# A weight stream whose 8192-byte rows lie in memory as two pieces of 4096 bytes

## The chip, the cores and the metric

The kernel runs on all 8 cores of one Trainium2 chip, one launch, the same program on each core with that core's share of the tokens. Every core has its own copy of the inputs. The metric is device time in microseconds of the slowest core; the runs shown took 285.23, 286.19 and 286.20 us, and their median, 286.19 us, is the time before.

## The reference

One decoder layer (model width 1024, 256 tokens, batch 1, float32) with two sub-layers, each behind an RMS norm whose shift, scale and gate come from a conditioning vector `c`:

```python
mod = jax.nn.silu(c) @ w_ada[layer] + b_ada[layer]
sh_m, sc_m, gt_m, sh_f, sc_f, gt_f = jnp.split(mod[:, None, :], N_MOD, axis=-1)
h = rmsnorm(x, norm_mix_g[layer]) * (1 + sc_m) + sh_m
proj = h @ w_in[layer]
...
att = dsa_attention(qa, ka, va, qi, ki, wi)
ret = retention_group(qr, kr, vr, gr)
mixed = jnp.concatenate([att, ret.astype(att.dtype)], axis=-1) @ w_out[layer]
x = x + gt_m * mixed
h = rmsnorm(x, norm_ffn_g[layer]) * (1 + sc_f) + sh_f
x = x + gt_f * peer_ffn(h, w_pq[layer], sub_keys[layer], u_emb[layer], v_emb[layer])
```

The first sub-layer is sparse attention (an indexer keeps 64 keys for each query) beside chunked retention. The second, `peer_ffn`, scores 128 + 128 half keys for each of 8 heads, picks 16 of 16384 experts for each head and token, and adds up `gate * gelu(u_e . h) * v_e` over the chosen experts. A last RMS norm ends the layer. What matters here is that every weight matrix is read once by every core, and that the experts are rows of a table that only the scores can name.

## The kernel before, in words

Each core computes 32 of the 256 tokens and the keys and values of all of them. Almost everything that it reads passes through one ring of 14 SBUF slots, `ring`, each of 128 partitions x 2048 float32 (8192 bytes in each partition, 1 MiB in all).

**The stream.** The weights are cut on the host into 50 units of the shape of a slot (`UNIT = 2048`), in the order of `STREAM`: 4 units for each of two modulations, 2 for each of the eight input projections with three transposed modulations of 4 units (`modT`, used by VectorE) between them, 4 for the output projection, 4 + 4 for the expert queries (`pq 0`, `pq 1`) and 2 for the first half of the last gate. `pitched` (line 1106) pads every row of 2048 floats by 64 floats (`PITCH = UNIT + 64`, line 47), so that rows of 8192 bytes begin 8448 bytes apart in memory. SP, which does nothing else, issues one DMA for each unit:

```python
if n >= RING:
    sp.wait_ge(*used(n - RING))
if n >= AHEAD:
    sp.wait_ge(slot_loaded[(n - AHEAD) % RING], 16 * ((n - AHEAD) // RING + 1))
...
sp.dma_start(unit(n)[:], stream[n, :, 0:UNIT]).then_inc(slot_loaded[n % RING], 16)
```

So at most `AHEAD = 4` units are on their way, and a unit waits until its slot has been used. TensorE waits for `slot_loaded` in front of the first product with a unit (lines 757 and 768 for the modulations and the gate, 810 and 820 for the input projections, 989 for the output projection, 1019 for the expert queries) and counts `units_used` up behind the last.

**The gathers.** When the scores of the first group of four heads are known, VectorE names 8, then 8, then 16 experts for each partition (`eid`, line 667), and POOL issues 32 indirect DMAs (line 319) into the same ring. Each takes 128 rows of 8192 bytes, one for each partition, at random places of a table whose rows lie without a gap. Gather `j` waits for the names and for the slot of unit `50 + j - 14`. VectorE forms the dot products (line 715) and TensorE the weighted sums (line 1047). Behind the gathers POOL issues the second half of the gate's weights: three DMAs of 128 rows of 4096 bytes (line 327, `gate_whole`) and two of 128 rows of 2048 bytes, whose rows lie back to back. Then the gate is closed, the last norm computed and the result stored, 128 rows of 512 bytes from SP and as many from ScalarE.

DMA queues by their names in the trace: q1 is SP's (the stream, a table, the first half of the output), q0 POOL's (gathers, gate), q10 ScalarE's, q8 and q14 fetch instructions.

Of the kernel before, what the change touches and what calls it, by code (L numbers as in the profile page):

```python
# [23 lines left out]
P = 128  # L24
# [19 lines left out]


UNIT = 2048
PITCH = UNIT + 64
RING = 14
LHS_RING = 4
W_IN = ("qi", "ka", "qa", "va", "kr", "qr", "vr", "gr")  # L50
# [40 lines left out]
def build(nc, own_in, xT, stream, gate_whole, gate_halves, keys_in, rows_in, cols_in, kiwi_in, tables, experts, out):  # L91
    with ExitStack() as ctx:
# [3 lines left out]
        def sem(name):  # L96
            return ctx.enter_context(nc.semaphore(name))
# [92 lines left out]
        def unit(n):  # L190
            return ring[n % RING]
# [9 lines left out]
        def used(n):  # L201

            pe, count = USER[n] if n < N_UNITS else (True, PE_UNITS + n - N_UNITS + 1)
            return units_used if pe else mod_units_used, count
# [26 lines left out]
        slot_loaded = [sem(f"slot_loaded{s}") for s in range(RING)]  # L231
# [54 lines left out]
        @block.sync  # L286
        def _(sp):
            sp.dma_start(own[:], own_in).then_inc(own_loaded, 16)
            for n in range(N_UNITS):
# [4 lines that stand above are left out]
                    sp.wait_ge(slot_loaded[(n - AHEAD) % RING], 16 * ((n - AHEAD) // RING + 1))  # L294
                if n == FIRST_UNIT["in", "qi"]:
                    sp.dma_start(tab[:], tables).then_inc(tab_loaded, 16)
                sp.dma_start(unit(n)[:], stream[n, :, 0:UNIT]).then_inc(slot_loaded[n % RING], 16)  # L297
            sp.wait_ge(out_ready, 1)
            sp.dma_start(out[:, 0:P], wide_junk[:, 0:P]).then_inc(stored, 16)
            sp.wait_ge(stored, 32)  # L300
# [840 lines left out]
```

## Time and profile before

| | |
|---|---|
| median of 3 runs | 286.19 us |
| the profiled execution's own time | 284.69 us |
| its span, slowest core (core 1) | 282.6 us |
| spans of the 8 cores | 280.5 to 282.6 us |
| DMA: packets, bytes, mean rate of core 1 | 13424, 91.22 MB, 323 GB/s |
| TensorE matmul busy, VectorE busy | 60%, 48% |

The span runs from a core's first to its last instruction; the rest of the execution's own time, 2.1 us, lies around it. A packet is one record of a DMA engine: here a row of data, or one of the 4-byte completion records that each DMA has on each of its 16 engines. The share of a queue is the time that its packets took, as a share of 16 engines' time. "us to landing" counts from the issue of a DMA to the last of its data.

### The profile page before, as it was taken

The page shows a single profiled execution, that of the slowest core. Times are in us where ns is not written, and L with a number is a line of the kernel's source. Part 1 is how long each engine was busy: PE and PEld are TensorE (multiplying, and loading weights), DVE is VectorE, ACT ScalarE, POOL GpSimd, SP SyncE. Part 2 cuts the span into 40 slices and gives each one's busy share as a digit, 9 for nine tenths or more (in the row PEclk, how much of TensorE's full clock was granted, in tenths as well). Part 3 has the DMA queues.
Part 4 walks back from the last instruction along what each step waited for, and adds up shares of the span by engine and source line. Part 5 has one row for each costly group of instructions (what it writes and reads, how often), then busy time and mean ns, then how long its engine had stood idle before and what let it go on. Part 6 is the DMA issues. An engine that isn't in the chain of part 4 may idle for free.

```text
span 282.6 us, 3592 instructions; the slowest of 8 cores (280.5 to 282.6 us)
## 1 busy us (share of the span) xinstructions
PE 170.9 (60%) x1423; PEld 80.7 (29%) x1423; DVE 136.6 (48%) x354; ACT 38.1 (13%) x93; POOL 40.2 (14%) x47
## 2 busy tenths in 40 slices
PE   2893596997699999996367522417433343343353
PEld 2651164444343446554143101201000000000021
DVE  4023023059980698925020940899455445445532
ACT  2430040000100401024012001221000000000020
POOL 3000000000000000000000474207535234000000
PEclk9999577899689999999959655755555555555557
DMA  6999999999999999999999999999999999999960
GB/s 146 318 332 351 334 337 346 329 355 343 344 335 325 313 339 354 336 340 336 342 340 349 339 349 343 300 341 347 339 341 343 334 344 339 347 332 355 329 228 19
DMA packets 13424, 91.22 MB, mean 323 GB/s; under 512 B 1664, under 2 KB 2064, under 8 KB 2656
## 3 DMA queue, kind: packets, MB, share of 16 engines
q1 hardware_dynamic: 7632, 52.70, 54.7%
q0 software_dynamic: 5344, 36.00, 37.6%
q10 hardware_dynamic: 432, 2.29, 3.1%
q8 instruction: 11, 0.18, 0.3%
q14 instruction: 5, 0.04, 0.0%
HBM read 90.86 MB, written 0.13 MB: 322 GB/s over the span
## 4 chain that ended last, share of the span: by engine, by line
DMA 72%; PE 8%; another core or an unknown queue 7%; DVE 5%; issue 3%; POOL 2%; ACT 1%; SPq 1%; DVEq 0%
DMA ring<-stream 47%; DMA ring<-experts,eid 25%; POOL ring L319 2%; PE ps L1047 1%; PE ps L768 1%; PE ps L810 1%; PE ps L828 1%; DVE shared L715 1%; ACT shared L335 1%; PE ps L873 1%; PE ps L757 1%; SPq L297 1%; PE ps L1032 1%; PE ps L1019 0%
## 5 line engine op out<-in xcount | busy, mean ns | idle before, releaser
L1047 PE MATMUL ps<-ring,lhs 128*32 128x256 f32 x256 | 34.6, 631 | 59.9 <-DVE lhs L706 58.2
L319 POOL DMA_INDIRECT ring<-experts,eid x32 | 34.7, 1086 | 195.8 <-DVE eid L667 155.8
L820 PE MATMUL ps<-ring,h 128*128 128x512 f32 x128 | 60.1, 627 | 0.0
L715 DVE CUSTOM_DVE_ANT_0 shared<-ring,shared 128x1024 f32<-128x1024 f32 x32 | 39.2, 1226 | 39.4 <-DMA ring<-experts,eid 39.3
L820 PEld LDWEIGHTS ps<-ring,h 128*128 128x128 f32 x128 | 25.3, 202 | 31.0 <-issue 31.0
L1047 PEld LDWEIGHTS ps<-ring,lhs 128*32 128x32 f32 x256 | 7.6, 141 | 86.3 <-issue 86.3
L516 DVE CUSTOM_DVE_ANT_0 ring<-ring,c_row 128x1024 f32<-128x1024 f32 x24 | 27.7, 1222 | 0.0
L335 ACT ACTIVATE shared<-ps 128x512 f32<-128x512 f32 (+1 forms) x16 | 7.8, 516 | 72.0 <-PE ps L828 25.6
L432 ACT ACTIVATE gelus<-dots 128x1 f32<-128x1 f32 x32 | 6.5, 203 | 80.1 <-DVE dots L715 77.9
L757 PE MATMUL ps<-ring,c_col 128*32 128x256 f32 x128 | 10.9, 477 | 7.8 <-DMA ring<-stream 7.8
L1019 PE MATMUL ps<-ring,hfT 128*32 128x256 f32 x128 | 10.6, 471 | 5.2 <-DMA ring<-stream 5.2
L639 DVE MAX8 val<-shared 128x8 f32<-128x128 f32 x4 | 1.1, 285 | 21.9 <-ACT shared L335 21.9
L810 PE MATMUL ps<-ring,h 128*32 128x128 f32 x256 | 9.5, 294 | 2.6 <-issue 2.4
L828 PE MATMUL ps<-ident,shared 128*128 128x128 f32 x20 | 4.1, 337 | 11.3 <-ACT shared L335 8.7
L706 DVE TENSOR_SCALAR lhs<-same_token,gelus,pick_gate 128x32 f32<-128x32 f32 x32 | 9.5, 298 | 0.1
L810 PEld LDWEIGHTS ps<-ring,h 128*32 128x32 f32 x256 | 7.8, 118 | 4.1 <-issue 3.2
L757 PEld LDWEIGHTS ps<-ring,c_col 128*32 128x32 f32 x128 | 4.1, 127 | 14.1 <-DMA ring<-stream 11.5
L472 DVE RECIPROCAL rstd<-rstd 128x288 f32<-128x288 f32 x1 | 2.0, 1953 | 12.0 <-ACT rstd L352 12.0
L485 DVE SCALAR_TENSOR_TENSOR mix_scale<-ps,in_cols 128x8 f32<-128x8 f32 x1 | 0.2, 167 | 15.1 <-PE ps L828 15.1
L1019 PEld LDWEIGHTS ps<-ring,hfT 128*32 128x32 f32 x128 | 4.1, 125 | 11.0 <-DMA ring<-stream 8.2
L833 PE MATMUL ps<-ident,c_col 128*128 128x128 f32 x16 | 3.8, 429 | 5.5 <-DVE c_col L459 5.5
L768 PE MATMUL ps<-ring,c_col 128*32 128x256 f32 x64 | 6.8, 577 | 0.0
(205 smaller groups left out, 167.1 us busy)
## 6 DMA issues: line engine op xcount, KB each, us to landing
ring<-stream SPq DMA_DIRECT2D x50, 1024.0 KB, 12.5
ring<-gate_whole POOLq DMA_DIRECT2D x3, 512.0 KB, 35.8
h<-xT ACTq DMA_DIRECT2D x1, 1152.0 KB, 8.6
h<-keys_in ACTq DMA_DIRECT2D x1, 1024.0 KB, 11.9
ring<-experts,eid POOLq DMA_INDIRECT x32, 34.3
ring<-gate_halves POOLq DMA_DIRECT2D x2, 256.0 KB, 35.9
kiwi<-kiwi_in POOLq DMA_DIRECT2D x1, 288.0 KB, 10.7
tab<-tables SPq DMA_DIRECT2D x1, 192.0 KB, 10.1
```

Source lines behind the costliest of these rows:

```text
L319: pool.indirect_dma_start(out=unit(n)[:], out_offset=None, in_=experts, in_offset=bass.IndirectOffsetOnAxis(ap=eid[:, j:j + 1], axis=0)).t ...
L335: e.activation(to, source, ACT.Copy).then_inc(done, 1)
L516: last = e.tensor_tensor_reduce(w, w, c_row[:], 1.0, 0.0, ALU.mult, ALU.add, mod_col[:, i, k:k + 1])
L706: e.tensor_scalar(lhs[j % LHS_RING][:], same_token[:, 0:TO], gelus[:, j:j + 1], gates[:, j:j + 1], ALU.mult, ALU.mult).then_inc(lhs_ready, 1)
L715: e.tensor_tensor_reduce(u_prod, unit(n)[:, 0:D], h_spread, 1.0, 0.0, ALU.mult, ALU.add, dots[:, j:j + 1]).then_inc(dot_ready, 1)
L757: last = e.matmul(ps[quarter(dq), MOD[m], 0:DQ], c_col[:, k:k + 1].to_broadcast([P, TO]), unit(n)[:, first:first + DQ], start=(k == 0), st ...
L768: return e.matmul(ps[quarter(dq), MOD[GT_F], 0:DQ], c_col[:, k:k + 1].to_broadcast([P, TO]), w, **flags)
L810: last = e.matmul(ps[quarter(g), bank, 0:P], own(k), block_w[:, P * g:P * g + P], start=(k == 0), stop=(k == KC - 1))
L820: last = e.matmul(ps[:, banks[c], :], h[:, k, P * c:P * c + P], block_w, start=(k == 0), stop=(k == KC - 1))
L828: return e.transpose(ps[:, bank, at:at + P], source, ident[:])
L1019: last = e.matmul(ps[quarter(g), QRY[q], 0:2 * P], hfT[:, k % 2, TO * (k // 2):TO * (k // 2) + TO], unit(n)[:, first:first + 2 * P], start ...
L1047: last = e.matmul(ps[quarter(dq), EXPERTS, 0:DQ], lhs[j % LHS_RING][:], unit(n)[:, first:first + DQ], start=(j == 0), stop=(j == N_GATHERS ...
```

## The change

Each row of a unit is stored as two pieces of 1024 floats (4096 bytes), each padded by 64 floats, so that pieces begin 4352 bytes apart and rows 8704 bytes apart. The DMA of a unit now reads 128 x 2 pieces of 4096 bytes into the same 8192 bytes of each partition. Bytes read, their place in SBUF, the number of DMAs, every wait and everything else stay as they are.

```diff
 UNIT = 2048
-PITCH = UNIT + 64
+PIECES = 2
+PIECE = UNIT // PIECES
+PITCH = PIECE + 64
...
-                sp.dma_start(unit(n)[:], stream[n, :, 0:UNIT]).then_inc(slot_loaded[n % RING], 16)
+                sp.dma_start(unit(n)[:].rearrange("p (a w) -> p a w", a=PIECES), stream[n, :, :, 0:PIECE]).then_inc(slot_loaded[n % RING], 16)
...
-        return np.pad(w, [(0, 0)] * (w.ndim - 1) + [(0, PITCH - UNIT)])
+        return np.pad(w.reshape(-1, P, PIECES, PIECE), [(0, 0)] * 3 + [(0, PITCH - PIECE)])
```

## Rows read from the trace of the kernel before

**Rows 1.** The page: span, DMA share in 40 slices, the two large queues
```profile
span 282.6 us, 3592 instructions; the slowest of 8 cores (280.5 to 282.6 us)
...
DMA  6999999999999999999999999999999999999960
...
q1 hardware_dynamic: 7632, 52.70, 54.7%
q0 software_dynamic: 5344, 36.00, 37.6%
```
**Rows 2.** The page: the chain that ended last, by engine and line
```profile
DMA 72%; PE 8%; another core or an unknown queue 7%; DVE 5%; issue 3%; POOL 2%; ACT 1%; SPq 1%; DVEq 0%
DMA ring<-stream 47%; DMA ring<-experts,eid 25%; POOL ring L319 2%; PE ps L1047 1%; PE ps L768 1%; PE ps L810 1%; PE ps L828 1%; DVE shared L715 1%; ACT shared L335 1%; PE ps L873 1%; PE ps L757 1%; SPq L297 1%; PE ps L1032 1%; PE ps L1019 0%
```
**Rows 3.** Waits of SP's queue: us in total, times, longest us
```profile
SPq L294 <- DMA ring<-stream: 101.2, 36, 6.6
SPq L297 <- DMA ring<-stream: 32.2, 9, 9.5
...
SPq L297 <- PE ps L810: 0.8, 3, 0.4
```
**Rows 4.** Line 297: time of an issue, ns, and from issue to landing, us
```profile
L297 SPq DMA_DIRECT2D ring<-stream x50: 327/328/1085, 1.2 to 157.8; - x50
...
DMA to landing us min/median/max: 11.5/12.5/20.0
```
**Rows 5.** DMA, 42 to 130 us (queue: packets, MB, share of 16 engines)
```profile
DMA packets 4088, 29.82 MB, mean 339 GB/s; under 512 B 453, under 2 KB 453, under 8 KB 453
...
q1 hardware_dynamic: 4082, 29.73, 99.2%
```
**Rows 6.** DMA, 184 to 262 us
```profile
DMA packets 3662, 26.66 MB, mean 342 GB/s; under 512 B 409, under 2 KB 409, under 8 KB 409
...
q0 software_dynamic: 3660, 26.63, 99.3%
```
**Rows 7.** DMA, 281 to 282 us
```profile
DMA packets 288, 0.13 MB, mean 131 GB/s; under 512 B 32, under 2 KB 288, under 8 KB 288
...
q1 hardware_dynamic: 144, 0.07, 22.8%
```
**Rows 8.** DMA, 274 to 276 us
```profile
DMA packets 15, 0.05 MB, mean 23 GB/s; under 512 B 4, under 2 KB 4, under 8 KB 15
...
q0 software_dynamic: 15, 0.05, 5.6%
```
**Rows 9.** DMA, 268 to 272 us
```profile
DMA packets 335, 1.24 MB, mean 309 GB/s; under 512 B 37, under 2 KB 37, under 8 KB 331
...
q0 software_dynamic: 335, 1.24, 94.8%
```
**Rows 10.** DMA, 187 to 200 us
```profile
DMA packets 622, 4.50 MB, mean 346 GB/s; under 512 B 73, under 2 KB 73, under 8 KB 73
```
**Rows 11.** Busy us: PE, PEld, DVE, ACT, POOL, then PEclk, DMA share, GB/s
```profile
45.00:130.00 85.00, 77.90 (x497) 39.90 (x500) 52.95 (x119) 10.18 (x20) 0.00 (x0) 0.92 0.99 338
```
**Rows 12.** DMA, 164 to 172 us
```profile
q0 software_dynamic: 202, 1.52, 54.8%
q1 hardware_dynamic: 168, 1.20, 43.6%
```
**Rows 13.** Timeline of POOL, 150 to 200 us: start us, us, instruction
```profile
178.82 0.94 POOL L319 DMA_INDIRECT ring<-experts,eid  x1 [3.88 <-PE ps L768]
...
191.21 1.83 POOL L319 DMA_INDIRECT ring<-experts,eid  x1 [10.25 <-PE ps L1047]
```
**Rows 14.** The page: the gathers' issues, median us to landing
```profile
ring<-experts,eid POOLq DMA_INDIRECT x32, 34.3
```

## The prediction

> **What bounds the kernel now.** I read the page's slices and queues first: the DMA engines are busy from the second slice to the one before the last, and SP's queue and POOL's take 54.7% and 37.6% of all engine time [rows 1]. The chain that ended last says the same: 72% of the span is DMA, 47% the stream and 25% the gathers [rows 2]. Then I asked whether it is the engines or their supply. SP waits for earlier units to land (101.2 and 32.2 us) and hardly ever for a slot to be used (0.8 us) [rows 3], and with four units queued a unit lands 12.5 us after its issue [rows 4]. From 42 to 130 us q1's packets fill 99.2% of the engines' time [rows 5]; TensorE, though 77.9 us of 85 busy [rows 11], waits for units, not the other way round. From 184 to 262 us the gathers fill 99.3% [rows 6]. So the end moves by the time that is added to the engines' work for the stream, one for one, as long as nothing leaves them idle.
>
> That work is counted per row. Stream: 4082 - 453 completion records = 3629 rows of 8192 bytes in 0.992 x 88 us x 16 engines = 1396.7 us, **384.9 ns** a row [rows 5]. Gathers: 3251 rows in 0.993 x 78 x 16 = 1239.3 us, **381.2 ns** [rows 6]. Regular rows 8448 bytes apart and rows at random places cost nearly the same.
>
> **The change part by part.** It removes 128 packets of 8192 bytes from each of 50 units and adds 256 of 4096. On each of 16 engines that is 8 more packets a unit, **400 more** in all; bytes and completion records stay.
>
> *What a packet costs beside its bytes.* Two thin stretches show it. At the end 128 rows of 512 bytes take 0.228 x 16 us = 3.65 us, 28.5 ns each [rows 7]; from 274 to 276 us, where the engines are 5.6% busy, 11 packets of 4096 bytes take 1.79 us, 163 ns each [rows 8]. The difference over 3584 bytes is 0.0375 ns a byte, which leaves 28.5 - 19.2 = **9.3 ns** that don't go with the bytes (the first are stores, and both hold a few completion records, so this is rough). By the same line 8192 bytes would take 9.3 + 307 = 317 ns where nothing is in the way, and the stream's 384.9 ns are then 82% work and 18% waiting. I charge the 9.3 ns in the part in which the engine works and let it hide in the part in which it waits: 9.3 x 0.82 x 400 = **3.1 us**.
>
> *Bounds.* Above: the one busy stretch with 4096-byte packets, from 268 to 272 us. It has 294 of them and 4 of 8192; 0.948 x 64 = 60.7 us, less 4 x 0.381, is 201 ns each, 402.4 ns for 8192 bytes [rows 9]. Against 384.9 that is 17.5 ns x 400 = 7.0 us. These packets come from another queue, in smaller DMAs, from rows without a gap, and the stretch is nearly at the end of the work, so I take it as an end of the range. Below: 0, if waiting shrinks by what a packet adds; and beyond that a gain, if short packets lessen the waiting. The best long stretch bounds it: 346 GB/s [rows 10] against 339 [rows 5], 52.43 MB in 151.5 instead of 154.7 us, 3.2 us less. I take 3.1 because the 9.3 ns are the only row for the very thing that the change adds, and it lies between the two ends.
>
> The Trainium skill, "DMA: Bandwidth & Descriptors", section "Why small descriptors are slow", states a fixed cost of about 3 cycles for each packet inside the engine. At the page's 850 MHz that is 3.5 ns, and an estimate by it alone is 400 x 3.5 = 1.4 us instead of 3.1. The row shows more than the page, and I stay with the row.
>
> *SP's issue.* An issue takes 328 ns, 1085 at most [rows 4]. Should twice the packets double it, 0.66 us stand against some 3.1 us a unit, in a queue that waits most of the time [rows 3]; zero, hidden by the three units still on their way. If that cover were gone, 50 x 0.33 = 16 us would appear.
>
> *The overlap with the gathers.* From 164 to 172 us both queues have work and pass about packet for packet: 168 of q1 against 202 of q0 [rows 12]. With half the size and the same turns the stream would get a third of the bytes: its 1.20 MB would take 10.5 us instead of 8, so the gate's two units land up to 2.6 us later. Late next would be TensorE's opening of the gate (L768) and the two gathers behind it on POOL, one of which waits 3.88 us for it already [rows 13]. The gathers take over the engines' time in the meantime, and their queue is deep, 34.3 us to landing [rows 14]: POOL's next wait, 10.25 us [rows 13], left the engines full [rows 6]. I put zero; without that cover it would be 2.6 us.
>
> *Sum.* The profiled execution's own time is 284.7 us (span 282.6, 2.1 around it): + 3.1 = 287.8. The median of the runs is 1.5 us above that execution, so the forecast is 286.2 + 3.1 = **289.3 us**, 1.1% slower; this case's own range is 287.7 to 293.2. I call 0.5%, 1.4 us, what a measurement of this kernel can tell from no change.
>
> **Rivals.**
>
> *No change: the memory behind the engines sets the pace.* Engines spend 18% of a row waiting, at the same 381 to 385 ns for two quite different patterns, and the eight spans lie within 2.1 us of each other [rows 1]; a common limit would look like this. Then 9 ns more in a packet only shorten its waiting, and 286.2 stays (to 287.6 if half shows). Against it: the 4096-byte packets from 268 to 272 us, which took more, not the same [rows 9]. The Trainium skill, "HBM Reference", section "Specifications (TRN2)", has such a rule: the two cores of a memory domain share its bandwidth, about 358 GB/s for each when both stream. The 339 to 346 GB/s of the rows neither reach that nor stand far off, so the trace doesn't decide it. To this case belongs, with a small chance, that the change doesn't do what it says: if both pieces of a row still went as one packet, q1 would keep 7632 packets and the time would stay.
>
> *Faster: shorter pieces wait less.* If the waiting arises where many engines read long rows at once, pieces of 4096 bytes that begin 4352 bytes apart could spread better over the memory. There are 68 ns of waiting in a row to be won (384.9 - 317). It decides once two pieces together take less than 384.9 ns: at the pace of rows 10 they would take 377, and the time 286.2 - 3.2 = 283.0. For it speaks that random rows go slightly faster than regular ones; against it that this difference is 1%, and the same rows 9. The Trainium skill, "DMA: Bandwidth & Descriptors", section "iDMA fabric", gives 702 GB/s in total for two cores that both stream 4 KiB rows. An estimate by it, 351 GB/s, would save 5.3 us; no run here shows that rate over a long stretch.
>
> *Slower by the turns alone*: the 2.6 us of the overlap appear on top or instead, 288.8 us. It would need the gathers' backlog to run dry near 180 us; I count it within the slower case.
>
> **How the numbers follow.** Slower, 0.43: it has the one measured price, and the only busy 4096-byte rows. No change, 0.33, of which 0.03 for a change that isn't carried out. Faster, 0.24. The range from 283.0 to 291.5 takes in the gain at its bound, no change, and the slower case to + 5.3 us; I leave out about 0.09 on either side. Cases on both sides hold much of the chance, hence the own range above.
>
> **What would show it.** q1 with about 7632 + 6400 = 14032 packets. From 42 to 130 us still 99% full, with packet pairs of 392 ns and the rate near 333 GB/s; 385 means no change, 377 the gain, 402 the upper bound. The last stream unit and every later event some 3 us later than now, the stretch behind 184 us unchanged in length and rate. I would be wrong in the mechanism, whatever the time, if the DMA share fell below 0.98 in the stream (SP's issue or a limit on short packets), if SP's issues grew beyond 1 us, or if idle slices came between 175 and 190 us (the turns).

## The result, and the profile after

The changed kernel takes 290.6 us (median of 4 runs, 289.84 to 291.37) against 285.88 us in the same comparison: ratio 1.0168, 95% interval 1.0149 to 1.0188, so 4.8 us slower. The forecast was slower, 3.1 us more. The spans of the eight cores were 280.5 to 282.6 us and are 285.6 to 287.9 us. All times and ratios, here and below, are of undisturbed runs; two of the twelve runs of e3_pairs, over 1.5% above its fastest, are left out as slow.

The page of the changed kernel: span, DMA share and GB/s in 40 slices, all packets, the two large queues (packets, MB, share of 16 engines).

```profile
span 287.9 us, 3592 instructions; the slowest of 8 cores (285.6 to 287.9 us)
...
DMA  6999999999999999999999989999999999999980
GB/s 163 300 325 314 334 333 332 319 318 335 324 342 334 333 324 339 313 336 336 333 327 323 330 311 290 335 348 336 344 335 351 337 345 338 344 339 330 320 286 20
DMA packets 19824, 91.22 MB, mean 317 GB/s; under 512 B 1664, under 2 KB 2064, under 8 KB 15456
...
q1 hardware_dynamic: 14032, 52.70, 55.4%
q0 software_dynamic: 5344, 36.00, 36.8%
```

Against [rows 1]: q1 has 14032 packets instead of 7632, exactly 6400 more, for the same 52.70 MB, so the change does what it says. Its packets took 0.554 x 287.9 = 159.5 us of every engine instead of 0.547 x 282.6 = 154.6: **4.9 us more**, and the time rose by 4.8. These are two different cores, 3 and 1; over all eight, q1's packets take 159.8 us on the mean instead of 155.0, 4.8 more. q0's took 105.9 instead of 106.3. The engines are as full as before.

The DMA in the same stretch as [rows 5], 42 to 130 us, core 3:

```profile
DMA packets 7498, 28.96 MB, mean 329 GB/s; under 512 B 441, under 2 KB 441, under 8 KB 7493
...
q1 hardware_dynamic: 7493, 28.89, 99.0%
```

7493 - 441 = 7052 packets of 4096 bytes in 0.990 x 88 x 16 = 1393.9 us, 197.7 ns each, 395.3 ns for 8192 bytes. The same sum over each of the eight cores gives 394.1 to 398.8, mean **396.1 ns**, where the kernel before has 382.3 to 385.7, mean **385.0**. This sum ("ns a row" below, always from 42 to 130 us and as the mean of eight cores) is the yardstick of the experiments. 11.1 ns x 400 = 4.4 us.

It has a weakness: it adds up the records of packets, and where records overlap it counts some time twice (some runs below show shares of over 100%). So a second figure stands beside it, the **pace**: the 88 us x 16 = 1408 us divided by the rows, whatever the records say. It is 388.8 ns before and 398.7 after, 9.9 more, or 4.0 us over 400 packets.

SP's issues of a unit, ns, and from issue to landing, us, against [rows 4]:

```profile
L299 SPq DMA_DIRECT2D ring<-stream x50: 539/540/1095, 1.2 to 163.0; - x50
...
DMA to landing us min/median/max: 11.8/13.1/19.4
```

An issue takes 0.21 us longer; from 42 to 130 us, with the engines 99% full, they don't run dry for it. The page shows the slowest core, 3, and its chain of waits reads quite unlike [rows 2]:

```profile
PE 38%; DMA 36%; DVE 17%; issue 4%; POOL 2%; SPq 1%; ACT 1%; another core or an unknown queue 1%; DVEq 0%
DMA ring<-experts,eid 24%; PE ps L822 22%; DMA ring<-stream 11%; DVE ring L518 3%; PE ps L812 3%; PE ps L830 2%; PE ps L991 2%; PE ps L1021 2%; POOL ring L321 2%; PE ps L1049 1%; PE ps L770 1%; DVE shared L645 1%; PE ps L1008 1%; DVE idx L647 1%; SPq L299 1%
```

TensorE seems to have become the bound. On that core it ran at a lower granted clock than core 1 in [rows 11] (busy us of PE, PEld, DVE, ACT, POOL; granted clock, DMA share, GB/s; in two stretches):

```profile
42.00:130.00 88.00, 81.37 (x469) 40.37 (x466) 52.77 (x123) 7.31 (x16) 0.00 (x0) 0.78 0.99 329
160.00:176.00 16.00, 12.88 (x189) 6.51 (x181) 8.91 (x43) 3.02 (x7) 4.49 (x5) 0.81 0.93 312
```

But [rows 2] and [rows 11] are of core 1. The same core 3 in the kernel before has nearly the same chain, a clock of 0.86, and more busy time of TensorE:

```profile
by line: DMA ring<-experts,eid 23.8%; PE ps L820 20.8%; DMA ring<-stream 11.4%; another core or an unknown queue 6.9%; DVE ring L516 3.2%; issue 3.1%; PE ps L828 2.8%; PE ps L810 2.4%; PE ps L1019 1.6%; POOL ring L319 1.6%; PE ps L989 1.6%;
42.00:130.00 88.00, 83.20 (x492) 41.98 (x492) 53.10 (x124) 7.78 (x17) 0.00 (x0) 0.86 1.00 339
```

So most of the contrast lies between cores, not between kernels: with that chain core 3 took 281.7 us before, no more than the others.

In the changed kernel TensorE of core 3 is 81.4 us of 88 busy at 0.78 of full speed (a mix of its levels of 1.2 and 2.4 GHz), so its waits for a unit lie next to work of its own, and the chain follows that work. The DMA engines are 99% full all the same; only from 160 to 176 us does this core lose 7% of 16 us, 1.1 us, because the names of the experts come late: its first gather is issued at 170.4 us, those of six other cores at 162.9 to 164.2. The two lower rates of the page, 311 and 290 GB/s, lie around that stretch. Core 0 reaches 287.4 us with a chain of 47.8% stream and 24.6% gathers, as in the kernel before (47.8% and 24.5%). Whether TensorE carries any of the 4.8 us is tested below.

### The profile page after: what moved, and what is told of

Same layout as the page of the kernel before. It is cut to its first block, busy times and chain, and to the rows that moved or that the text cites. A ratio compares the mean times of both kernels' runs of the same rounds, so it can differ in the third digit from the quotient of the medians.

```text
span 287.9 us, 3592 instructions; the slowest of 8 cores (285.6 to 287.9 us)
## 1 busy us (share of the span) xinstructions
PE 185.9 (65%) x1423; PEld 87.1 (30%) x1423; DVE 136.5 (47%) x354; ACT 38.1 (13%) x93; POOL 40.6 (14%) x47
## 3 DMA queue, kind: packets, MB, share of 16 engines
q1 hardware_dynamic: 14032, 52.70, 55.4%
## 4 chain that ended last, share of the span: by engine, by line
PE 38%; DMA 36%; DVE 17%; issue 4%; POOL 2%; SPq 1%; ACT 1%; another core or an unknown queue 1%; DVEq 0%
DMA ring<-experts,eid 24%; PE ps L822 22%; DMA ring<-stream 11%; DVE ring L518 3%; PE ps L812 3%; PE ps L830 2%; PE ps L991 2%; PE ps L1021 2%; POOL ring L321 2%; PE ps L1049 1%; PE ps L770 1%; DVE shared L645 1%; PE ps L1008 1%; DVE idx L647 1%; SPq L299 1%
## 5 line engine op out<-in xcount | busy, mean ns | idle before, releaser
L822 PE MATMUL ps<-ring,h 128*128 128x512 f32 x128 | 70.6, 719 | 0.0
L822 PEld LDWEIGHTS ps<-ring,h 128*128 128x128 f32 x128 | 28.8, 230 | 37.2 <-issue 37.1
L759 PE MATMUL ps<-ring,c_col 128*32 128x256 f32 x128 | 10.7, 476 | 7.8 <-DMA ring<-stream 7.8
L812 PE MATMUL ps<-ring,h 128*32 128x128 f32 x256 | 10.4, 319 | 3.0 <-issue 3.0
L812 PEld LDWEIGHTS ps<-ring,h 128*32 128x32 f32 x256 | 8.8, 128 | 4.4 <-issue 4.0
L1021 PE MATMUL ps<-ring,hfT 128*32 128x256 f32 x128 | 9.4, 451 | 0.3 <-DMA ring<-stream 0.3
L784 PE MATMUL ps<-rows,ident 128*32 128x256 f32 x8 | 3.5, 485 | 6.0 <-issue 6.0
L770 PE MATMUL ps<-ring,c_col 128*32 128x256 f32 x64 | 6.4, 531 | 0.6 <-issue 0.6
L849 PE MATMUL ps<-shared,mean_w 128*128 128x288 f32 x16 | 5.7, 529 | 1.2 <-ACT shared L349 1.2
L502 DVE TENSOR_TENSOR shared<-ps,tab 128x512 f32<-128x512 f32 (+1 forms) x6 | 3.3, 557 | 6.6 <-PE ps L822 4.1
## 6 DMA issues: line engine op xcount, KB each, us to landing
tab<-tables SPq DMA_DIRECT2D x1, 192.0 KB, 10.3
```

The lines of the kernel that those rows point to most:

```text
L759: last = e.matmul(ps[quarter(dq), MOD[m], 0:DQ], c_col[:, k:k + 1].to_broadcast([P, TO]), unit(n)[:, first:first + DQ], start=(k == 0), st ...
L770: return e.matmul(ps[quarter(dq), MOD[GT_F], 0:DQ], c_col[:, k:k + 1].to_broadcast([P, TO]), w, **flags)
L812: last = e.matmul(ps[quarter(g), bank, 0:P], own(k), block_w[:, P * g:P * g + P], start=(k == 0), stop=(k == KC - 1))
L822: last = e.matmul(ps[:, banks[c], :], h[:, k, P * c:P * c + P], block_w, start=(k == 0), stop=(k == KC - 1))
L1021: last = e.matmul(ps[quarter(g), QRY[q], 0:2 * P], hfT[:, k % 2, TO * (k // 2):TO * (k // 2) + TO], unit(n)[:, first:first + 2 * P], start ...
```

## The experiments

Three theories. **A**: a packet costs its engine a fixed time, wherever its bytes lie, and nothing hides it. **B**: not the number of packets but the new spacing of rows makes the memory slower. **C**: TensorE, at a lower clock, has become the bound. Each group of experiments (e1 to e4, e5 to e7, e8 and e9) ran on one chip beside the kernel before, and a ratio is to that. The changed kernel itself did not run beside them, so a few tenths of a per cent between its 1.0168 and theirs can't be put down to the kernels.

**e1_four: twice the dose.**

```diff
-PIECES = 2
+PIECES = 4
```

> Four pieces of 2048 bytes, 2304 bytes apart: 512 packets a unit, 1200 more on each engine than before. Theory A (a packet costs a fixed time of its engine, whatever its place, and nothing hides it): 9.3 ns each gives 286 + 11.2 = 297 us, the 12.2 ns that the changed kernel seems to show (4.9 us over 400 packets) give 286 + 14.6 = 300.5 us; 8192 bytes of the stream take about 413 to 421 ns of engine time. Theory B (it is the new spacing of the rows that makes the memory slower, not their number): no proportion, 288 to 293 us, near the changed kernel's 290.6. Theory C (TensorE, at a lower clock in the changed kernel, has become the bound): about 290.6 us, since its work is the same.

Measured: 299.13 us, ratio 1.0431 (1.0381 to 1.048), some 12.3 us more. Core 5, 42 to 130 us:

```profile
DMA packets 13992, 27.87 MB, mean 317 GB/s; under 512 B 424, under 2 KB 424, under 8 KB 13986
...
q1 hardware_dynamic: 13986, 27.78, 101.6%
```

13562 packets of 2048 bytes in 1.016 x 1408 us are 105.5 ns each, 421.9 ns a row; the eight cores' mean is 422.0, 1 ns above A's window. So 385.0, 396.1, 422.0 for one, two and four pieces: 11.1 ns for the first packet added, and 12.3 ns as the mean of three. But the share above 100% says that records overlap here, and the pace tells more of the time: 388.8, 398.7, 415.8 ns, which is 9.9 ns for the first packet added and 9.0 as the mean of three. The whole time gives 12.3 us / 1200 = 10.3 ns. The price is about the same for each packet added. B's and C's 288 to 293 us are out as the whole cause.

**e2_nogap: the spacing alone, with whole rows.**

```diff
-PITCH = UNIT + 64
+PITCH = UNIT
```

> The kernel before with its rows of 8192 bytes back to back, 8192 instead of 8448 bytes apart; packets as before. Theory A: 285.2 to 286.6 us, the stream at 383 to 386 ns a row. Theory B: the spacing matters, so a change of over 1% to either side, and a stream row away from 384 ns.

Measured: 286.63 us, ratio 1.0004 (0.9981 to 1.0027); 387.0 ns a row, 1 ns above A's window, and a pace of 390.0. The gap between whole rows is worth 1 or 2 ns a row here and nothing that the time shows.

**e7_inner: the packets alone, with the rows' old spacing.** The gap of 256 bytes moves from behind a row to its middle; rows begin 8448 bytes apart as before.

```diff
-PITCH = PIECE + 64
+GAP = 64
+PITCH = UNIT + GAP
...
+                             bass.AP(stream.tensor, n * P * PITCH, [[PITCH, P], [PIECE + GAP, PIECES], [1, PIECE]]))
...
+        first, second = w[..., 0:PIECE], w[..., PIECE:UNIT]
+        return np.concatenate([first, np.zeros_like(w[..., 0:GAP]), second], axis=-1)
```

> Two packets of 4096 bytes a row, but rows 8448 bytes apart as in the kernel before: the gap of 256 bytes lies between the two halves of a row instead of behind it. Theory A: the packets alone cost it, 290 to 291.3 us and 394 to 398 ns for 8192 bytes. Theory B: rows 8704 bytes apart are what costs, so 285.3 to 286.7 us and 384 ns.

Measured: 289.7 us, ratio 1.0132 (1.0104 to 1.016). Core 2, 42 to 130 us:

```profile
DMA packets 7559, 29.21 MB, mean 332 GB/s; under 512 B 444, under 2 KB 444, under 8 KB 7553
...
q1 hardware_dynamic: 7553, 29.12, 99.7%
```

7109 packets in 0.997 x 1408 us are 394.9 ns a row, the eight cores' mean 397.2, the pace 397.4. With the old spacing of rows 1.3% of the 1.7% is there, and 8.6 of the 9.9 ns of the pace. What the last 0.4% is, which e4_far lacks too, is not shown.

**e4_far: the same packets far apart.** All first halves of a unit lie ahead of all second halves.

```diff
-stream[n, :, :, 0:PIECE])
+stream[n, :, :, 0:PIECE].rearrange("a p w -> p a w"))
...
-w.reshape(-1, P, PIECES, PIECE)
+w.reshape(-1, P, PIECES, PIECE).transpose(0, 2, 1, 3)
```

> 4096-byte pieces as in the changed kernel, but with all first halves of a unit ahead of all second halves: the two pieces of a row lie 557056 bytes apart, neighbouring rows 4352. Theory A: as the changed kernel, 290 to 291.3 us, 8192 bytes at 394 to 398 ns. Theory B: another spacing, another time, over 1% away from 290.6 us to either side. Theory C: 290 to 291.3 us.

Measured: 290.2 us, ratio 1.0124 (1.0077 to 1.0171); 400.4 ns a row, 2 ns above A's window of 394 to 398. But q1's share is 100.2 to 100.5% on the eight cores, so records overlap here too, and the pace is the changed kernel's, 398.9 against 398.7 ns. The spacing shows neither in the pace nor in the time, and B falls as the main cause.

**e5_lite_before and e6_lite_after: less of TensorE.** Both kernels leave out every second block of the sums for the keys and values, half of TensorE's largest work:

```diff
-                    for c in range(TC):
+                    for c in range(TC if k % 2 == 0 else 0):
...
-                                        stop=(k == KC - 1))
+                                        stop=(k == KC - 2))
```

> The kernel before with half of TensorE's work on the keys and values left out (of the 8 blocks of the model width that each of the four projections ka, va, kr, vr adds up, the 4 odd ones are skipped). Theory A: the stream sets the pace, so 285.3 to 286.7 us as before. Theory C: TensorE matters here, so 1 us or more below the kernel before.

> The changed kernel with the same half of TensorE's work left out. Theory A: 4.0 to 5.3 us above its own counterpart with rows in one piece (290 to 291.3 us), as with the whole work, and a chain of waits that is DMA again. Theory C: the changed kernel is late because TensorE is, so without that work under 2 us above its counterpart, below 288.5 us.

Measured: 285.19 us, ratio 0.9984 (0.9962 to 1.0005), and 289.57 us, ratio 1.0132 (1.0107 to 1.0157): the pair lies 4.4 us apart, 1.5%, with half of TensorE's largest work left out. The chain of e6_lite_after's slowest core is the stream's again:

```profile
DMA 72%; issue 12%; PE 8%; POOL 3%; DVE 2%; SPq 1%; ACT 0%; DVEq 0%; POOLq 0%
DMA ring<-stream 38%; DMA ring<-experts,eid 34%; PE ps L822 3%; POOL ring L321 3%; PE ps L812 1%; PE ps L1049 1%; PE ps L770 1%; SPq L299 1%; PE ps L830 1%; PE ps L946 1%; PE ps L991 0%; DVE gate L606 0%; DVE lhs L708 0%; DVE hf L627 0%; DVE hf L626 0%
```

Rows take 385.8 and 395.0 ns, at a pace of 389.5 and 397.6. C falls: the chain that named TensorE on core 3, in both kernels, named the neighbour of the wait, not its cause.

**e3_pairs: the opposite change.** The 14 slots become 7 pairs, each one SBUF tensor with one semaphore; 25 DMAs carry rows of 16384 bytes.

```diff
-            for n in range(N_UNITS):
+            for n in range(0, N_UNITS, PAIR):
...
-                sp.dma_start(unit(n)[:], stream[n, :, 0:UNIT]).then_inc(slot_loaded[n % RING], 16)
+                sp.dma_start(slots[n % RING // PAIR][:], stream[n // PAIR, :, 0:PAIR * UNIT]).then_inc(slot_loaded[n % RING], 16)
```

> The opposite change: two units in one DMA, rows of 16384 bytes into two neighbouring slots, 25 DMAs, 3200 packets instead of 6400, 200 fewer on each engine. Theory A: 9.3 to 12.2 ns saved on each, 286 - 1.9 to 286 - 2.4 = 283.5 to 284.1 us, provided that waiting for two units at once costs nothing in the end. Theory B: no gain, 285.5 to 286.5 us. Theory C: no gain or a loss, since TensorE gets its units later, 286 to 289 us.

Measured: 288.1 us (median of ten runs), ratio 1.0049 (1.0016 to 1.0082), a little slower, where A wanted 283.5 to 284.1. DMA from 42 to 130 us on core 2, and one of SP's waits there (us in total, times, longest):

```profile
DMA packets 2044, 29.76 MB, mean 338 GB/s; under 512 B 227, under 2 KB 227, under 8 KB 227
...
q1 hardware_dynamic: 2039, 29.69, 99.4%
```
```profile
SPq L297 <- PE ps L823: 7.1, 1, 7.1
```

1812 packets of 16384 bytes in 0.994 x 1408 us are 772.4 ns each, 386.2 ns for 8192 bytes; the cores' mean is 390.0, above the 385.0 of the kernel before. So A holds downwards in size, from 8192 to 2048 bytes, and was not seen to hold upwards: packets of 16384 bytes won nothing. This run changes more than the packets: the wait shows that units in pairs also make SP wait for TensorE, 7.1 us at once. How much of the half per cent is that, and how much the pace, wasn't separated.

**e8_single_before and e9_single_after: the price with the engines not full.** A theory **F** joins here: the price is paid in waiting for a loaded memory, and falls where the load does. One unit on its way instead of four:

```diff
-AHEAD = 4
+AHEAD = 1
```

> The kernel before with one unit on its way instead of four (AHEAD = 1), so that the engines pause between units and wait less for the memory. Some 340 to 380 us in all, the engines 60 to 75% busy in the stream, a row of 8192 bytes at 315 to 345 ns instead of 384. Theory A (a fixed time of the engine): a base for the run beside it, nothing more. Theory F (the price is paid in waiting for a loaded memory): the same.

> The changed kernel with one unit on its way. Theory A: two packets still take 8 to 12 ns more than one row in one piece beside it, since the price is the engine's own; over 50 units in turn, 8 packets more on each engine, 50 x 8 x 9.3 ns = 3.7 us, 3 to 5 us longer. Theory F: where there is less waiting the price falls, under 5 ns a row, and under 2 us in all.

Measured, 60 to 200 us, core 0 of the first and core 2 of the second:

```profile
DMA packets 3905, 28.48 MB, mean 203 GB/s; under 512 B 433, under 2 KB 433, under 8 KB 433
...
q1 hardware_dynamic: 3890, 28.32, 57.5%
```
```profile
DMA packets 6850, 26.47 MB, mean 189 GB/s; under 512 B 400, under 2 KB 400, under 8 KB 6845
...
q1 hardware_dynamic: 6845, 26.40, 55.6%
```

Over the eight cores a row takes 377.0 ns in one piece (372.6 to 381.8) and 383.3 in two (380.2 to 386.5): **6.3 ns** for the added packet with q1 at 55.6 to 59.5% of the engines' time, 11.1 at 99%. That lies between A's 8 to 12 and F's under 5, so neither was right; the cores scatter by as much as the price, and that part of it comes with the load is suggested, not shown. A plain miss is the row itself: 377.0 ns, where 315 to 345 were expected from the line of the prediction. With some 40% of the engines' time free, a row is only 8 ns shorter than in the full stream. (Within a unit all 16 engines still work at once; what is gone is the next unit behind it.) The whole times, 381.52 and 402.37 us, were a miss for both: 20.9 us apart, not 2 to 5. Here nothing lies beside a unit's own delay, and its landing takes 5.4 instead of 5.0 us:

```profile
ring<-stream SPq DMA_DIRECT2D x50, 1024.0 KB, 5.0
```
```profile
ring<-stream SPq DMA_DIRECT2D x50, 1024.0 KB, 5.4
```

50 x 0.4 us are the 20 us. SP's longer issue (328 and 540 ns again) would account for 0.21 us of it and 8 x 6.3 ns = 0.05 us for the packets; the other 0.15 us stays open.

## Why the prediction was right, and where it was mis-sized

**The bound, the counting and the sign held.** q1 kept 98.8 to 99.7% of the engines' time in the stream, 400 packets more on each of them came out at 4.8 us of queue time, and the end moved by 4.8 us, one for one. The stretch behind the stream kept its length (117.4 and 117.7 us from the first packet of a gather to the end, as the mean of eight cores) and its pace (342 GB/s from 187 to 265 us, as in [rows 6]). None of the three signs of a wrong mechanism came: that share stayed above 0.98, an issue takes 0.54 us, and from 175 to 190 us the engines are 98% busy or more on every core. The result lies in the forecast's own range of 287.7 to 293.2 us.

**The mis-sized term is "9.3 x 0.82 x 400 = 3.1 us".** It measured 4.8 us in the time, 4.4 by the yardstick and 4.0 by the pace. The factor 0.82 was an assumption, that a packet's fixed time hides where its engine waits for the memory, and no run bears it out. The undiminished 9.3 ns would give 3.7 us here and 11.2 for e1_four's 1200 packets; the pace gave 9.9 ns a packet and 9.0, the time 12.0 and 10.3. Nor is the 18% of waiting itself shown: it rests on the 317 ns of a row "where nothing is in the way", drawn from [rows 7, 8], and with one unit on its way a row still took 377.0 ns. The 9.3 ns come from the same rough line and fit the full stream, but not the 6.3 ns of e9_single_after. So the price was in the right region and its split into work and waiting was not established; that the size came out within a factor of 1.6 is partly luck.

**The upper bound was too high**, 17.5 ns against 11.1: the packets of [rows 9], 402.4 ns a pair, were slower than any of the experiments' 4096-byte streams, the nearest being e4_far with 400.4.

**"No change" falls.** It needed the waiting to give way to what a packet adds, and a row took 9.9 ns longer by the pace. The Trainium skill's rule in "HBM Reference", section "Specifications (TRN2)", a fixed share of about 358 GB/s for each of two streaming cores, would have left the pace alone; here it went from 339 to 329 and 317 GB/s with the size of the packets, so the rule doesn't set it. Whether the price is paid inside the engine or by the memory on shorter requests, no run here separates. The Trainium skill's fixed cost of some 3 cycles a packet ("DMA: Bandwidth & Descriptors", section "Why small descriptors are slow"), 1.4 us as an estimate, has the right sign and is about a third of what was measured. **"Faster" falls** with e7_inner and e4_far: of the three layouts in halves none was faster than the one in whole rows, and with the same packets their paces lie at 397.4, 398.7 and 398.9 ns a row.

**SP's issue** grew by 0.21 us, within the 0.33 allowed for, and nothing in the stream waited for it with four units on their way; e9_single_after shows what a longer delay of each unit costs without that cover. It wasn't the number of packets that did it: e7_inner and e4_far issue in 368 ns with as many, and are slower than the kernel before all the same.

**The overlap with the gathers** was hidden as forecast, but the delay was far larger than 2.6 us. Core 0 of the changed kernel, 176 to 184 us, some 8 to 16 us into the gathers:

```profile
DMA packets 431, 2.79 MB, mean 349 GB/s; under 512 B 47, under 2 KB 47, under 8 KB 135
...
q0 software_dynamic: 332, 2.42, 86.2%
q1 hardware_dynamic: 98, 0.36, 13.4%
```

The stream still moves 0.36 MB there, and the engines are full all the while. On core 0 of the kernel before, its last unit ended at 173.3 us, 9.5 us after the first packet of a gather; now it ends at 185.1 us, 16.6 us after. That is 11.8 us later, where the prediction looked for some 3. The slowest landing of a unit, 19.0 to 20.6 us on the eight cores before, is 18.8 to 24.2 now. The mechanism was the one foreseen. From 171 to 175 us the queues pass nearly packet for packet, as in [rows 12]:

```profile
q0 software_dynamic: 133, 0.96, 70.5%
q1 hardware_dynamic: 107, 0.41, 27.2%
```

The size was not: the 2.6 us were worked out from 8 us of the overlap alone. Over all of it (168.5 to 185.5 us, and 163.8 to 173.8 before) q1 moved 1.24 MB instead of 1.08, in pieces that each stood behind a gather's row. As an estimate, twice the turns of 198 + 381 instead of 385 + 381 ns, for 1.15 times the bytes, make the overlap 1.7 times as long; it grew 16.6 / 9.5 = 1.75 times.

## What to carry to other kernels

Where the DMA engines are full, count packets for each engine, and price one by splitting or joining them in a run of its own: here 9 to 12 ns for every packet added below 8192 bytes, by the pace, the yardstick or the time, and nothing won above 8192. Don't let a cost hide in waiting that no run has shown. Where shares go above 100%, take the rows that landed in a stretch and not the sum of their records. And read the chain of waits with the share of the full resource beside it, and on the same core before and after: where an engine is nearly as busy as the bound, the chain names whichever came last.

## What the runs showed of the hardware

Cutting 8192-byte rows cost 9.9 ns a packet by the pace at 4096 bytes and 9.0 on average at 2048 (11.1 and 12.3 by the sum of records, which overlap at 2048); joining them to 16384 won nothing (390.0 against 385.0 ns a row, in a run that also made SP wait). With one unit on its way, at some 57% of the engines' time, the price was 6.3 ns by the sum of records. Two queues with work passed nearly packet for packet (107 against 133 from 171 to 175 us), so the one with the smaller packets got the smaller part of the bytes. An issue of a unit takes SP 328 ns with one piece a row, 540 where all pieces of a unit lie at one even step (the changed kernel, e1_four), and 368 where they don't (e7_inner, e4_far): the shape of the pattern counts, not the number of packets.
